# The even layer of a hybrid step: norm of q and k per token, S5 outputs with the states stationary, attention units of both key groups

### What does this kernel compute?

```python
def even_mixer(h, pos, kv_window, ssm0, w_in, g_q, g_k, sinks, ...):
    q, k, v, u = jnp.split(h @ w_in, [512, 640, 768], axis=-1)   # 8 heads, 2 key heads, head 64
    q = rope_partial(rmsnorm(q.reshape(bsz, L, 8, 64), g_q), pos)
    k = rope_partial(rmsnorm(k.reshape(bsz, L, 2, 64), g_k), pos)
    ...
    attn = banded_attention(q, k, v, sinks)      # or, for the samples, over the cached window too
    ssm_out, sr, si = s5_mixer(u, ...)
    mixed = jnp.concatenate([attn, ssm_out], axis=-1)
    return mixed @ w_out, k_all[:, -WINDOW:], v_all[:, -WINDOW:], sr, si

def s5_mixer(u, ...):      # 32 groups of 16 inputs and 64 complex states
    ...                    # scan of the states sr, si
    y = einsum('blgp,ghp->blgh', sr, c_re) - einsum('blgp,ghp->blgh', si, c_im) + d_skip * uf
    g = jax.nn.gelu(y, approximate=False)
    out = g * jax.nn.sigmoid(g @ w_glu + b_glu)
```

### Which lines change?

- The squares of a q or k chunk are summed per token: the squares are the stationary operand and the two columns of a head selector the moving one, so that the sums come out with tokens on partitions. The factor for k is applied to k transposed; that for q becomes the scale of the exponential.
- k and then the q chunks are squared, swapped and rotated between and beside panels 6 to 9 (two q chunks after them). GpSimd does the product with the cosine and the sum.
- U is loaded by 8 copies instead of 16. The kernel matrix is brought to G through HBM by 8 + 8 copies instead of 16 direct ones.
- The S5 outputs have U and H as stationary operands, so that tokens come out on partitions; TensorE transposes them back, and Y no longer goes through HBM.
- A unit of attention is one block, two heads of each key group; units alternate between two pairs of score banks. Key groups alternate in the order of the products.
- The sigmoid becomes a tanh; the sample work is put into the first output panel, which takes the S5 chunks first.

```diff
@@ TensorE: beside the panels
+        def head_sums(n):
+            c = NORMED[n]
+            pe.wait_ge(S["sq"], n + 1)
+            for i in range(4):
+                pe.matmul(ps[:, 4, 8 * n + 2 * i:8 * n + 2 * i + 2], B.sq[:, i * P:(i + 1) * P], cols[:, NH - 2:NH], start=True, stop=True)
...
+        def swapped(n):
+            c, w = NORMED[n], B.sw[min(n, 1)]
+            taken(pe, EVEN_ORDER.index(c))
+            pe.matmul(ps[:, 7, :], w[:], proj[:, c, 0:LP], start=True, stop=True)
+            pe.matmul(ps[:, 4, swapped_sample(n)], w[:], proj[:, c, LP:T], start=True, stop=True).then_inc(S["swap"], 1)
...
         panel(6, 0, 2)
+        pe.wait_ge(S["e"], 8)
+        head_sums(0)
+        pe.wait_ge(S["swg"], 2)
+        swapped(0)
         increments(0)
...
-        panel(8, 0, 4)
-        for q in range(4):
-            panel(8, 4 + q, 5 + q)
-            kernel_rows(q)
-        panel(9, 0, 4)
+        key_rows()
+        panel(8, 0, 1)
+        kernel_rows()
+        panel(8, 1, 3)
+        key_columns()
+        panel(8, 3, 6)
+        pe.wait_ge(S["k"], 2)
+        value_rows()
+        panel(8, 6)
+        pe.wait_ge(S["v"], 3)
+        head_sums(1)
+        swapped(1)
+        panel(9, 0, 3)
...
+        pe.wait_ge(S["rs"], 2)
+        head_sums(2)
         swapped(2)
+        panel(9, 3)
@@ TensorE: the S5 outputs
-                pe.matmul(out, G[:, 2 * j + two, :], U[:, 2 * j + two, 0:NS], start=True, stop=False)
-                for x in range(2):
-                    ins = pe.matmul(out, F[x][hp, j, 1:SUB + 1, :].rearrange("p a b -> p (a b)"), H[x][hp, j, 0:NS],
-                                    start=False, stop=x == 1)
+            for two in range(2):
+                for a in range(4):
+                    pe.matmul(ps[0:NS, 5 + two, a * P:(a + 1) * P], U[:, 8 * m + 2 * a + two, 0:NS], G[:, 8 * m + 4 * two + a, :],
+                              start=a == 0, stop=False)
+            for a in range(4):
+                for x in range(2):
+                    for two in range(2):
+                        hp, j = slice(two * S5P, (two + 1) * S5P), 4 * m + a
+                        ins = pe.matmul(ps[0:NS, 5 + two, a * P:(a + 1) * P], H[x][hp, j, 0:NS],
+                                        F[x][hp, j, 1:SUB + 1, :].rearrange("p a b -> p (a b)"), start=False, stop=a == 3 and x == 1)
@@ TensorE: the order after the panels
-        for u in range(8):
-            if u + 1 < 8:
-                scores(u + 1)
-            transposes(u)
-            outputs((4, 3, 4, 3, 2, 0, 0, 0)[u])
-            values(u)
+        scores(0)
+        pe.wait_ge(S["rs"], 3)
+        head_sums(3)
+        swapped(3)
+        scores(1)
+        pe.wait_ge(S["rs"], 4)
+        head_sums(4)
+        swapped(4)
+        pe.wait_ge(S["rs"], 5)
+        pe.wait_ge(S["ms"], 3)
+        for u in range(8):
+            if u < 4:
+                outputs(u)
+            elif u == 4:
+                cached_keys()
+                states()
+            else:
+                gated(u - 5)
+            transposes(u)
+            if u < 4:
+                output_columns(u)
+            if u == 2:
+                pe.wait_ge(S["rope"], 5)
+            if u < 6:
+                scores(u + 2)
+            if u == 7:
+                sample_scores(0)
+            values(u)
+        gated(3)
+        sample_scores(1)
+        pe.wait_ge(S["ex"], 9)
+        panel(EVEN_OUT, 0, 2, a=y, before=first_out, order=order)
+        sample_transposes(0)
+        panel(EVEN_OUT, 2, 3, a=y, before=first_out, order=order)
+        sample_values(0)
+        sample_transposes(1)
+        panel(EVEN_OUT, 3, 4, a=y, before=first_out, order=order)
+        sample_values(1)
+        panel(EVEN_OUT, 4, a=y, before=first_out, order=order)
@@ GpSimd: the rotation
+        def rotate(n):
+            c = NORMED[n]
+            pool.wait_ge(S["swap"], n + 1)
+            if n < 2:
+                pool.wait_ge(S["cosg"], 2 - n)
+            pool.tensor_tensor(proj[:, c, :], proj[:, c, :], B.cos_q[:] if n else cos, ALU.mult).then_inc(S["qc"], 1)
+            pool.wait_ge(S["qc"], n + 1)
+            pool.wait_ge(S["rs"], n + 1)
+            pool.tensor_tensor(proj[:, c, :], proj[:, c, :], B.sq[:], ALU.add).then_inc(S["rope"], 1)
@@ copies of the kernel matrix to G
+    def kernel_to_g(eng, subs):
+        kd_v = B.k_d.rearrange("h (g x) -> h g x", x=P)
+        eng.wait_ge(S["k_out"], 128)
+        eng.wait_ge(S["zero"], 1)
+        for s in subs:
+            row = SUB - 1 - s
+            eng.dma_start(G[row * S5H:(row + 1) * S5H, :, s * S5H:P], kd_v[:, :, 0:P - s * S5H]).then_inc(S["g_in"], 16)
```

More of the change, by code:

```diff
@@ L562, in even_buffers @@
[L562 to L569, removed]
+    tails = [Region(nc, K.panels_at + n * FH * P * 4 + DC * P * 4) for n in range(6)]
@@ new lines, in even_buffers @@
+    B.k_nat = [tails[0]("at_k_a", [P, 3, P]), tails[1]("at_k_b", [P, 2, P])]
+    B.v_nat = [tails[2]("at_v_a", [P, 3, P]), tails[3]("at_v_b", [P, 2, P])]
+    B.mx, B.nm = (tails[1]("at_" + n, [P, UN, QG]) for n in ("mx", "nm"))
+    B.dk, B.es = (tails[3]("at_" + n, [P, UN, QG]) for n in ("dk", "es"))
+    B.sw = [tails[4](f"at_swap_{n}", [P, P]) for n in "kq"]
+    B.den, B.inv = tails[4]("at_den", [P, UN, QG]), tails[4]("at_inv", [P, 44])
+    B.band_in = Region(nc, tails[5].at)("at_band_in", [P, 2 * P])
@@ L579, in phase_even @@
     g = K.g_even
-    cols, back, swap, cos, sin = (K.table(x) for x in ("head_cols", "head_back", "rope_swap", "rope_cos", "rope_sin"))
-    Y = U
+    cols, swap, cos, sin = (K.table(x) for x in ("head_cols", "rope_swap", "rope_cos", "rope_sin"))
     S = {n: sem("e_" + n) for n in (
@@ L658, in _ @@
             load(4 + m)
[L659 to L664, removed]
+        u_rows(sp, range(0, SUB // 2))
         load(8)
@@ L671, in _ @@
                 .then_inc(S["h_in"], 16)
[L672 to L680, removed]
+        load(10)
@@ L730, in _, with panel @@
     def _(pe):
-        def panel(p, k0=0, k1=DC, a=(K.xh, K.xl), before=None):
+        def panel(p, k0=0, k1=DC, a=(K.xh, K.xl), before=None, order=range(DC)):
             s, i = p % 2, p // 2
@@ new lines, in key_columns, with value_rows @@
+        def key_columns():
+            pe.wait_ge(S["kn"], 3)
+            for i in range(4):
+                pe.transpose(ps[:, 7, i * P:(i + 1) * P], nat(B.k_nat, i), K.ident)
+            pe.transpose(ps[:, 4, K_B], B.k_nat[1][0:LS, 1, :], K.cst[0:LS, 0:LS]).then_inc(S["kb"], 1)
+        def value_rows():
+            for i in range(4):
+                pe.transpose(ps[:, 7, i * P:(i + 1) * P], proj[:, 5, i * P:(i + 1) * P], K.ident)
+            pe.transpose(ps[0:LS, 4, V_T], proj[:, 5, LP:T], K.ident).then_inc(S["vt"], 1)
@@ L905, in _ @@
-        ins.then_inc(S["ssq"], 1)
-        outputs(7)
-        pe.wait_ge(S["v"], 1)
-        pe.transpose(ps[0:LS, 4, 0:P], proj[:, 5, LP:T], K.ident).then_inc(S["vt"], 1)
-        def spread(n):
-            c = (4, 0, 1, 2, 3)[n]
-            if n:
-                pe.wait_ge(S["qn"], n)
-            else:
-                pe.wait_ge(S["inv"], 1)
-            for h in range(2):
-                ins = pe.matmul(ps[:, h, 0:HT], back[0:NH, c * P:(c + 1) * P], B.inv[:, h * HT:(h + 1) * HT], start=True, stop=True)
-            ins.then_inc(S["sp"], 1)
@@ L967, in scores @@
+        head_sums(2)
+        swapped(2)
+        panel(9, 3)
+        def scores(u):
+            i, hh = units[u]
+            ks, lo = keys(u), (i - 1) * P if i else 0
+            if u >= 2:
+                pe.wait_ge(S["ex"], u - 1)
+            if u < 2:
+                taken(pe, 8 + u)
+            for kv in range(2):
+                bank = ps[:, 2 * (u % 2) + kv, :].rearrange("p (c k) -> p c k", c=2)
                 pe.matmul(bank[:, :, ks], B.identr[:], B.band[:, ks].unsqueeze(1).broadcast_to([P, 2, ks.stop - ks.start]),
@@ L986, in values @@
+            for kb in ((0, 1) if i else (1,)):
+                for cc in range(2):
+                    for kv in range(2):
+                        ins = pe.transpose(ps[:, 4 + 3 * kv, (2 * kb + cc) * P:(2 * kb + cc + 1) * P],
+                                           pm[u % 2][:, 2 * cc + kv, kb * P:(kb + 1) * P], K.ident)
+            ins.then_inc(S["t"], 1)
         def values(u):
-            i, kv = units[u]
+            i, hh = units[u]
             pe.wait_ge(S["pa"], u + 1)
             pe.wait_ge(S["pd"], u + 1)
-            if kv == 0 and i:
-                pe.wait_ge(S["lo"], i)
@@ L992, in values @@
-            for hh in range(2):
-                out = ps[rows(kv), 4, hh * 2 * P:(hh + 1) * 2 * P]
-                for kb in ((0, 1) if i else (1,)):
-                    ins = pe.matmul(out, B.v_nat[:, i - 1 + kb, rows(kv)], pt[kv][:, hh, kb * 2 * P:(kb + 1) * 2 * P],
-                                    start=kb == 0 or not i, stop=kb == 1)
-            ins.then_inc(S["pv"], 1)
-        outputs(2)
-        pe.wait_ge(S["kc"], 2)
-        pe.wait_ge(S["rope"], 1)
```

(181 more changed lines are left out.)

714 lines of the change are left out of this document (294 added, 420 removed).

### What did one profiled run look like?

How to read it: one execution, slowest core, us unless ns; L and a number is a source line. 1 busy time by engine, 2 the same in 40 slices (tenths; PEclk the granted TensorE clock), 3 DMA queues, 4 the chain that set the end, 5 groups by cost and what they waited for, 6 DMA issues and landing times. The chain is left out here.

```text
span 1497.6 us, 25204 instructions
## 1 busy us (share of the span) xinstructions
PE 1424.6 (95%) x10400; PEld 1331.4 (89%) x10400; DVE 664.5 (44%) x910; ACT 432.4 (29%) x667; POOL 146.7 (10%) x140
## 2 busy tenths in 40 slices
PE   6677999789999999999999999999999999999998
PEld 5676676459999999999998888889999999999998
DVE  3935432436544422444555344337754442344432
ACT  6121212333422211222224244445232221122211
POOL 2590000004200000000230000000500000000000
PEclk9789556989999999999999999999999999999999
DMA  5272100312433331333322121212333233222332
GB/s 151 65 85 51 70 1 8 81 50 81 136 91 91 100 97 57 93 88 89 97 68 72 44 59 46 58 45 71 100 105 92 84 105 91 70 85 84 95 97 80
DMA packets 242168, 117.30 MB, mean 78 GB/s; under 512 B 45060, under 2 KB 237528, under 8 KB 242088
## 3 DMA queue, kind: packets, MB, share of 16 engines
q1 hardware_dynamic: 237576, 116.15, 28.1%
q10 hardware_dynamic: 4528, 0.24, 0.2%
HBM read 108.03 MB, written 8.16 MB: 78 GB/s over the span
## 5 line engine op out<-in xcount | busy, mean ns | idle before, releaser
L315 PE MATMUL ps<-xh,whi 128*128 128x272 f32 x1408 | 291.7, 288 | 2.0 <-DVE wlo L274 2.0
L315 PE MATMUL ps<-xh,wlo 128*128 128x272 f32 x1408 | 291.4, 288 | 0.0
L315 PE MATMUL ps<-xl,whi 128*128 128x272 f32 x1408 | 290.3, 288 | 0.0
L315 PEld LDWEIGHTS ps<-xh,whi 128*128 128x128 f32 x1408 | 221.5, 188 | 2.6 <-issue 2.5
L315 PEld LDWEIGHTS ps<-xl,whi 128*128 128x128 f32 x1408 | 221.2, 188 | 0.0
L315 PEld LDWEIGHTS ps<-xh,wlo 128*128 128x128 f32 x1408 | 219.8, 189 | 0.0
L274 DVE TENSOR_TENSOR wlo<-wraw,whi 128x1024 fp32r<-128x1024 f32 (+1 forms) x118 | 165.1, 1399 | 98.3 <-ACT whi L269 93.9
L269 ACT CAST whi<-wraw 128x1024 fp32r<-128x1024 f32 (+1 forms) x118 | 133.1, 1128 | 139.5 <-PE ps L315 139.5
L315 PE MATMUL ps<-hh,whi 128*128 128x272 f32 x704 | 145.7, 288 | 0.0
L315 PE MATMUL ps<-hl,whi 128*128 128x272 f32 x704 | 145.5, 288 | 0.0
L315 PE MATMUL ps<-hh,wlo 128*128 128x272 f32 x704 | 145.4, 288 | 0.0
(11 more groups left out here) (507 smaller groups left out, 2087.6 us busy)
## 6 DMA issues: line engine op xcount, KB each, us to landing
wraw<-in_w_gate SPq DMA_DIRECT2D x88, 256.0 KB, 3.0
wraw<-in_w_up SPq DMA_DIRECT2D x88, 256.0 KB, 3.0
wraw<-in_w_down SPq DMA_DIRECT2D x32, 384.0 KB, 3.7
wraw<-in_w_in_odd SPq DMA_DIRECT2D x48, 256.0 KB, 3.1
wraw<-in_w_down SPq DMA_DIRECT2D x32, 320.0 KB, 3.1
wraw<-in_w_in_even SPq DMA_DIRECT2D x20, 256.0 KB, 4.2
wraw<-in_w_out_odd SPq DMA_DIRECT2D x16, 256.0 KB, 3.1
ev_xs<-in_x_prompt SPq DMA_DIRECT2D x2, 1024.0 KB, 6.6
```

Of the source, the lines that this page charges most:

```text
L315: ins = pe.matmul(K.ps[:, 2 * s + h, 0:HT], w[s][:, k, :], a[:, k, h * HT:(h + 1) * HT], start=start, stop=stop)
```

### What were the times without the change?

| | us |
|---|---|
| time before, median of 3 runs | 1498.5 (1498.1 to 1499.82) |
| the profiled execution | 1499.42, span 1497.6 |
| TensorE matmuls busy (PE) | 1424.6 (95%) |
| TensorE weight loads busy (PEld) | 1331.4 (89%) |
| VectorE busy (DVE) | 664.5 (44%) |
| ScalarE busy (ACT) | 432.4 (29%) |
| GpSimd busy (POOL) | 146.7 (10%) |

### What was predicted before the run?

TensorE, busy 95% of the span, sets the end; before the first output panel it is slow. Terms 150 + 22 + 98 + 17 = 287 instead of 338 us, about 51 us less: 1447 us expected, between 1422 and 1476.

### Faster or slower?

The edit saved 5.3% of the run time.

The kernel takes 1419.16 us after the change (median; 1418.06 to 1423.11) against 1498.85 us before on the same chip: a ratio of 0.9473, 95% interval 0.9453 to 0.9493, so 79.7 us less. The range of the prediction ended at 1422 us, 3 us above it.

What follows compares the result with a forecast made beforehand.

Steps and rivals of the forecast that it cites:

- The idle gap of 11.27 us: Between last input and first output panel: ScalarE waits until the copies into G have landed; 11.27 us.
- TensorE slow rather than short of work, and latency after 250 us: Between last input and first output panel: clock 0.50 while busy (175 to 200 us); after 250 us chained units.
- The S5 outputs "gain little themselves": S5 output products, 128 instead of 72 columns: 25 us at full, 49 us at half clock, so little gain.
- Four units with S5 outputs at 14 us each, four without at 10.5: Eight attention units behind the first softmax: four with S5 outputs 14 us each, four without 10.5; 98 us.
- The overlap: Products alternating between halves of the array may overlap; named as possible, without a size.
- the last rotations and the first softmax: Behind the input panels: the last two rotations and the first softmax take 22 us.
- the gate's end and the stretched first output panel: Behind the units: gate's end and first output panel, stretched by sample work, 17 us more than a plain panel.
- The norm of q and k beside the panels: Input panels: key norm, transposes and three rotations beside them move their end from 139 to about 150 us.
- the spreading products: Products that spread the norm over 128 rows, ahead of the first output panel; the change removes them, 10.9 us.
- The way to the other side: Strongest opposing case: half clock throughout and longer waits among the panels add 40 us, 1505 us; slower: chance 0.05.

### Why the time fell by more than predicted

**The main cause.** In the kernel before, TensorE works through the lead-in, the S5 outputs and the attention at half clock: it is busy all the time from 163 to 252 us and is granted 1.2 of 2.4 GHz. After the change it has nearly the full clock in that stretch: the mean granted clock goes from 0.70 over 204 us to 0.92 over 107 us, some 52 of the 97 us that the stretch loses (an estimate; the input panels ahead of it end 15.5 us later, so 82 are left in the two profiles). Runs show that the new form of the products is what does it. The kernel before with nothing but the operands of the S5 outputs exchanged (128 moving columns instead of 72) was 33.5 us faster, with the price of a group at full clock unchanged (0.95 and 0.96 us): its clock came back at 193.6 instead of 252 us. The kernel after with 72 columns and with no two products of different halves of the array side by side was some 32 us slower (35.4 by the medians), and three of its units ran at 0.50 for 61.4 us without a gap; with 72 columns but the scores and values of the two halves still overlapping it was not clearly slower (1423.6 us). The idle gap of 11.27 us ahead of the stretch is not the cause by itself: the kernel before was back at 1.00 behind it and fell to 0.50 at 163.4 us inside S5 products of 72 columns, without a pause. Why such products are granted half the clock the runs do not show.

**TensorE slow rather than short of work, and latency after 250 us: right.** The prediction read this from the profile before. The stretch has as many matmul instructions after as before (642 and 643). Behind waits of 2.49 and 2.77 us in the later units of the kernel before the clock is 0.54 and 0.55.

**The S5 outputs "gain little themselves": wrong for the kernel before, and this was the first step to fail.** Their price was scaled from other products at a given clock, as if the form of the products did not move the clock. The exchange of operands alone in the old kernel gave 33.5 us. The price itself, 25 us at full clock, was too high: after the change the eight groups of a unit take 3.8 us at full clock (195.81 to 199.61 us), 15 us in all, where the kernel before needs 31 (32 groups at 0.96). The order does that and not the number of columns: with 72 columns in the new order a unit's groups take 3.9 us. In the new kernel the same exchange put back gave 1418.8 instead of 1419.2 us, because another part of the change also brings the clock back: the scores and values of two key groups, which overlap in the two halves of the array. Eight score instructions of two groups take 1.07 us, four of one group 1.06 us. In the runs either one brought the clock back (128 columns alone in the old kernel, the overlap with 72 columns in the new one); only without both did it stay at 0.50 for long.

**Four units with S5 outputs at 14 us each, four without at 10.5: mis-sized, and this is the miss in numbers.** The first unit's S5 outputs start at 166.4 us; from there the four units took 37.4 us (9.4 each), the other four 32 us (8.0 each), 69.4 instead of 98 us. The prediction does not say for which clock its 14 us stand. After the change the fourth unit takes 8.0 us at full clock (195.8 to 203.8 us); with no two products of different halves side by side it took 12.0 us at full clock and the units ahead of it 20 to 22 at half. So 14 us is above even the price at full clock without overlap. The overlap, to which the prediction's sum gives no price though its text calls it possible, is worth some 4 us of such a unit, and the clock over the eight units was 0.92. The other terms nearly cancel: the input panels ended at 155.3 us instead of about 150; the last rotations and the first softmax took 11.1 instead of 22 us; the gate's end and the stretched first output panel 20.8 us beyond a plain panel of 5.9 instead of 17. 155.3 + 11.1 + 69.4 + 20.8 is 256.6 us where 287 was forecast.

**The norm of q and k beside the panels: right.** About 150 us was forecast for the end of the input panels; it was 155.3 us after the change, and 149.4 to 155.2 us in the runs with the same panels. Two waits, for the k swap and for the squares of q, show in the timeline of the kernel after (start, length, idle before), and the window shows the clock that follows the first:

```profile
101.04 2.07 PE L872 MATMUL ps<-ev_proj,at_swap_k 128*128 128x512 f32 x2 [5.45 <-DVE at_swap_q L1521]
136.90 1.84 PE L864 MATMUL ps<-cst,at_sq 128*128 128x2 f32 x8 [5.75 <-ACT at_sq L1204]
```

```profile
101.00:105.00 4.00, 3.96 (x32) 2.87 (x32) 3.75 (x9) 0.00 (x0) 3.92 (x2) 0.50 0.00 0
```

In return the way from the last input panel to the first transposed probabilities went from 71.9 us (139.85 to 211.7) to 17 us. It held 16 of the 32 S5 groups before and holds 8 now; the other 8 have gone into the units. That the lead-in shortens because the norm lies beside the panels was read from the two traces and not tested by a run of its own; in it are also the gap of 11.27 us, the spreading products (10.9 us busy) and some of the half clock.

**The tail.** From the last values to the end of the first output panel it was 50.6 us and is 26.7 us. The prediction had this in its 17 us and did not say where it comes from. With the gates moved back behind the units the kernel was 17 to 19 us slower (1438.2 us): among the units they fill time in which TensorE would wait for VectorE, and they keep the clock at 1.00 there (0.62 without them). That the outputs are there in time because they no longer go through HBM is argued and was not tried apart.

**The new attention units by themselves** did not shorten that part once the clock is accounted for: in the kernel before with 128 columns the way from the first transposes to the last values takes 63.7 us (202.4 to 266.1), after the change 63.5 us (172.3 to 235.8), both at a mean clock of 0.95. But the new ones hold 24 S5 groups instead of 16, three gates and half of the sample scores in that time.

**The way to the other side** (half clock throughout, 1505 us) did not come; the kernel after with 72 columns and no overlap, which brought the half clock back to three units, ended at 1454.6 us.

The Trainium skill, "TensorE: Matmul & The Clock Gate", section "What's actually happening", says that the gate's ratio is set by how busy the engine has been recently. The idle gaps and the lower clock behind them agree (0.50 after the 5.45 us wait above); the 61.4 us at 0.50 in the kernel with 72 columns and no overlap, for 61.36 us of which the profile counts TensorE as busy, do not, if busy means that instructions run. The Trainium skill, "TensorEngine Tiling (Array Packing)", section "Key Properties", says that different tiles can run their products in parallel; this trace agrees with the 1.07 us above for twice as many instructions.

What stays open: why TensorE is granted 0.50 while it is busy without a pause, which of the three (128 columns, overlap in the F products, overlap in scores and values) would be enough alone from the first unit on, what the second pair of score banks is worth, and the share of the lead-in that is due to the order beside the panels.

### What carries over to other kernels?

Look at the granted clock before counting products: a TensorE that is busy all the time at 0.50 has time to give back without an instruction taken away (a group of S5 products went from 1.62 to 0.95 us), and exchanging stationary and moving operand so that more columns move, or interleaving products of different halves of the array, are cheap ways to try it. Estimate such a change at both clocks, say for each term which one it assumes, and give overlap between the halves a price of its own. Work that is moved off a stretch can cost more than it took there, if it was what kept TensorE busy between the waits of other engines.

### What was not expected of the hardware?

- TensorE with no idle gap in its records stayed at 1.2 GHz for 88 us in the kernel before (163 to 252 us) and for 61.4 us in the kernel after with 72 columns and no overlap. What it did at the returns: 272-column swaps at 193.6 us in the old kernel with 128 columns, scores and values of two key groups at 179.8 us in the new one with 72 columns and the loops over the halves exchanged. The clock also fell without a pause before it: inside S5 products of 72 columns at 163.4 us in the kernel before and at 203.8 us in the new one with 72 columns and the loops exchanged (after 16.5 us at full clock), and inside the spreading products, which use 10 rows, at some 166 us in the old kernel with 128 columns.
- Four score instructions on one half of the array followed by four on the other overlap almost fully (1.07 us for both, 1.06 us for one); an exchange of loops does not undo it. With sixteen F instructions on each half the exchange did (3.27 instead of 1.90 us). For the scores a full-array product between them did: each four then took 1.05 us, as in this timeline of the kernel after with 72 columns and no overlap:

```profile
233.35 1.13 PE L945 MATMUL ps<-ev_proj 64*128 64x256 f32 x4
234.40 0.50 PE L942 MATMUL ps<-at_band,at_identr 128*128 128x512 f32 x1
234.84 1.13 PE L945 MATMUL ps<-ev_proj 64*128 64x256 f32 x4
235.90 0.65 PE L969 MATMUL ps<-at_pt,at_v_a 128*64 128x256 f32 x2
```

- Taking three gates of 3.8 us each out of three units made these units 3.9 us longer (27.8 instead of 23.9 us), at a granted clock of 0.62 instead of 1.00.
